# Neighbourhood attention inside a two-block network: the projection cut into sixteen like pieces, and the probabilities divided on VectorE before they are turned

## The chip, the cores and the metric

One core of one Trainium2 chip runs the whole program in one launch. The metric is the device time of that launch in microseconds; lower is better. All data is in float32; the large products are made of three passes on operands that are split into a high and a low part.

## The reference, cut to what matters

The network has two blocks. The change touches one mixer of the first block, the neighbourhood attention over 512 latent tokens (8 rows of 64) and 256 context tokens, with 16 heads of 64:

```python
q_l, k_l, v_l = jnp.split(h_lat @ w_qkv, 3, axis=-1)
q_c, k_c, v_c = jnp.split(h_ctx @ w_qkv, 3, axis=-1)
...
s_nb = s_nb + bias[None]                       # a window of 8 x 16 keys
s_cx = jnp.einsum('bchd,blhd->bhcl', q_r, k_c) # all context keys
p = jax.nn.softmax(jnp.concatenate([s_nb, s_cx], axis=-1).astype(jnp.float32), axis=-1)
...
return jnp.einsum('bhcij,bicjhd->bchd', p_nb, v_win) + jnp.einsum('bhcl,blhd->bchd', p_cx, v_c)
```

Its context output is not wanted here, only the latent one. What stands around it (gated linear attention, convolutional feed-forward nets, a second block with three branches) is not touched.

## The kernel before, in words

Each engine runs its own program in order; semaphores join them. The stage is written as one schedule, `na_turns` (L1710), which every engine walks with its own versions of five steps: `project`, `spread`, `scores`, `flip`, `values`. A step that an engine has no part in is empty.

The work is 8 pairs of heads (`tl`), and 4 blocks of 128 queries (`m`) for each, so 32 turns (`it`). The turns of one pair take the place of a period here. One turn is, in each engine's program order:

- `spread(it)`: VectorE takes the reciprocal of the two sums and makes `dg`, two diagonal 128x128 matrices with the reciprocals on them (L1925 to L1931).
- `scores(it + 1)`: TensorE makes the scores of the next turn (four products from `QT` and `KTt`, L1813); VectorE adds the bias and takes the maxima (L1915), ScalarE takes the exponentials into `Pm`, with their sums (L1898).
- two `next(bg)`: two steps of the background, the projection of the next pair.
- `flip(it)`: TensorE multiplies `Pm` by `dg`, which divides and transposes at once (L1827, eight float32 products of 128x128); VectorE copies the result from PSUM to `PT` (L1933).
- two more `next(bg)`.
- `values(it)`: TensorE multiplies `VX`, the turned values, by `PT` (L1836), and VectorE copies the result out (L1940).

The background, `project` of TensorE (L1785), makes for the next pair q (512 columns), k latent (512), v latent (512), v context (256) and k context (256), each as 8 steps of k times three passes, cut in two halves by a `yield`. Behind them come three groups of three transposes (`pe.tr`, L1808) that turn `VT` into the nine blocks of `VX`. That is sixteen `yield`s, four for each turn: turn 0 of a period has q and k latent, turn 1 v latent and v context, turn 2 k context and the first transposes, turn 3 the remaining transposes alone. ScalarE evacuates each product one step behind (L1864, L1883, L1894), and makes the high part of the next weights (`split_act`, L1854); GpSimd makes their low part (`split_pool`, L1955), in pieces of 512 columns. SyncE loads weights and biases (L1729).

PSUM banks: the scores of two turns take banks 0 to 3, the output bank 6, and the background rotates over banks 4, 5 and 7 (`banks([4, 5, 7])`, L1817): a group waits until the group three takes earlier has been evacuated. The first projection, before turn 0, runs alone with all eight banks.

Of the kernel before, what the change touches and what calls it, by code (L numbers as in the profile page):

```python
# [8 lines left out]
ALU = mybir.AluOpType  # L9
ACT = mybir.ActivationFunctionType  # L10
# [53 lines left out]
class Events:  # L64
# [6 lines left out]
    def at(self, *key):  # L71

        if not key or key[0] is None:
            return None, 0
        if not self.sem:
            return None, 0
        return self.sem[key[0]], self.count[key]
# [142 lines left out]
def program(nc, T, out, ctx):  # L220
# [178 lines left out]
    def emptied(pe, before):  # L399
        for x in before:  # L400
            pe.wait_ge(*at(*x))
# [1293 lines left out]
    VX = [naa(9 * 128).rearrange("p (c e) -> p c e", c=9) for _ in range(2)]  # L1695
    Pm = [naa(1024).rearrange("p (h t) -> p h t", h=2) for _ in range(2)]
    PT = [naa(1024).rearrange("p (h c t) -> p h c t", h=2, c=4) for _ in range(2)]
    dg = [naa(256).rearrange("p (h t) -> p h t", h=2) for _ in range(2)]
    nst = [naa(6) for _ in range(2)]
    VT = naa(TA)  # L1700
    nhh, nhl = (z[:, :].rearrange("p (k t) -> p k t", k=8) for z in NF[:2])
# [8 lines left out]
    def na_turns(project, spread, scores, flip, values):  # L1710
        run(project(0))
        scores(0)
        for it, (tl, m) in enumerate(na_work):
            if m == 0:
                bg = project(tl + 1) if tl < 7 else iter(())
            spread(it)
            if it + 1 < len(na_work):
                scores(it + 1)
            next(bg, None)
            next(bg, None)  # L1720
            flip(it)
            next(bg, None)
            next(bg, None)
            values(it)
# [4 lines left out]
    def na_sp(sp):  # L1729
        W = T["na_w_qkv"][0]  # L1730
        todo = [(p, tl) for tl in range(8) for p in ("qk", "v")]

        def fetch():
            if todo:
                p, tl = todo.pop(0)
                stream(sp, ("na" + p, tl), ("na_lo", p, tl), [(W, 0, 8, tl * 128, 128), (W, 0, 8, 1024 + tl * 128, 128)]
                       if p == "qk" else [(W, 0, 8, 2048 + tl * 128, 128)])
        for _ in range(3):
            fetch()

        def project(tl):
            fetch()
            for _ in range(6):
                yield
            fetch()
            for _ in range(10):
                yield

        def scores(it):
            if it < 3:  # L1750
                sp.after("f0")
            else:
                sp.wait_ge(*at("na_max", "n_mx", it - 3, 1))
            sp.dma(nbias[it % 3], T["na_bias"][it]).then_inc(*sp.up(f"ld_bias{it % 3}", it))
        na_turns(project, idle, scores, idle, idle)

    def na_pe(pe):
# [9 lines left out]
            pe.mm(o, wh[:, k, :], nhl[:, k, c], False, False)  # L1767
            return pe.mm(o, wl[:, k, :], nhh[:, k, c], False, k == 7)

        def qk(tl, parts):  # L1770
            for what, j, (t0, tn) in parts:
                o_ = 0 if what == "q" else 1024
                wh, wl = w8(o_, 1024), w8(2048 + o_, 1024)
                o, before = cur["rg"].take("na_made", "n_in", tl, j)
                emptied(pe, before)
                for k in range(8):
                    pe.wait_ge(*at("nl", "na", k, int(t0 == 0)))
                    t = three(o[:, 0:tn], wh, wl, slice(t0, t0 + tn), k)
                    if k == 7:
                        t.then_inc(*pe.up("na_in_full", "n_full", tl, j))  # L1780
                    if k == 3:
                        yield
                yield

        def project(tl):  # L1785
            pe.wait_ge(*at("na_lo", "qk", tl))
            yield from qk(tl, NQK[:2])
            wh, wl = w8(4096, 1024), w8(5120, 1024)
            pe.wait_ge(*at("na_lo", "v", tl))
            for s, (t0, tn) in enumerate(LC):  # L1790
                o, before = cur["rg"].take("na_made", "n_vt", tl, s)
                emptied(pe, before)
                for k in range(8):
                    pe.wait_ge(*at("nl", "na", k, s))
                    t = three(o[:, 0:tn], wh, wl, slice(t0, t0 + tn), k)
                    if k == 7:
                        t.then_inc(*pe.up("na_in_full", "nv_full", tl, s))
                    if k == 3:
                        yield
                yield  # L1800
            yield from qk(tl, NQK[2:])
            for g in range(3):
                o, before = cur["rg"].take("na_made", "n_vx", tl, g)
                emptied(pe, before)
                pe.wait_ge(*at("na_made", "n_vt", tl, 1))
                for c in range(3):
                    v = V_AT[3 * g + c]
                    t = pe.tr(o[:, c * 128:c * 128 + 128], VT[:, v:v + 128], ident)  # L1808
                t.then_inc(*pe.up("na_in_full", "nvx_full", tl, g))
                yield  # L1810
                yield

        def scores(it):  # L1813
            tl, m = na_work[it]
# [11 lines left out]

        def flip(it):  # L1827
            z = it % 2
            pe.wait_ge(*at("n_dg", it))
            for hf in range(2):  # L1830
                o = psum("n_pt", it, 1)[:, 512 * hf:512 * hf + 512]
                for c in range(4):
                    t = pe.mm(o[:, c * 128:c * 128 + 128], Pm[z][:, hf, c * 128:c * 128 + 128], dg[z][:, hf, :], True, True)
                t.then_inc(*pe.up("nt_full", it, hf))

        def values(it):  # L1836
# [14 lines left out]
    def na_act(act):  # L1851
# [9 lines left out]
        split_act("qk", 0)  # L1861
        norm_act(act, "na", LC, ada_gain(1, 0, f_col)[1], na_parts)

        def qk(tl, what, j, t0, tn):  # L1864
            yield
            act.wait_ge(*at("na_in_full", "n_full", tl, j))
            if tl >= 2:
                act.wait_ge(*at("ns_full", 4 * (tl - 2) + 3))
            act.f(QT[tl % 2] if what == "q" else KTt[tl % 2][:, t0:t0 + tn], psum("na_made", "n_in", tl, j)[:, 0:tn], ACT.Copy,
                  scale=64 ** -0.5 if what == "q" else 1.0).then_inc(*act.up("na_made", "n_in", tl, j))  # L1870
            yield

        def project(tl):
            u = tl % 2
            split_act("v", tl)
            for what, j, (t0, tn) in NQK[:2]:
                yield from qk(tl, what, j, t0, tn)
            for s, (t0, tn) in enumerate(LC):
                yield
                act.wait_ge(*at("na_in_full", "nv_full", tl, s))  # L1880
                if tl:
                    act.wait_ge(*at("na_in_full", "nvx_full", tl - 1, 2))
                act.f(VT[:, t0:t0 + tn], psum("na_made", "n_vt", tl, s)[:, 0:tn], ACT.Copy).then_inc(*act.up("na_made", "n_vt", tl, s))  # L1883
                yield
            what, j, (t0, tn) = NQK[2]
            yield from qk(tl, what, j, t0, tn)
            if tl < 7:
                split_act("qk", tl + 1)
            for g in range(3):
                yield  # L1890
                act.wait_ge(*at("na_in_full", "nvx_full", tl, g))
                if tl >= 2:
                    act.wait_ge(*at("no_full", 4 * (tl - 2) + 3))
                act.f(VX[u][:, 3 * g:3 * g + 3, :], psum("na_made", "n_vx", tl, g)[:, 0:384].rearrange("p (c e) -> p c e", c=3),  # L1894
                      ACT.Copy).then_inc(*act.up("na_made", "n_vx", tl, g))
                yield

        def scores(it):  # L1898
            z = it % 2
# [10 lines left out]
    def na_dve(dve):  # L1910
# [14 lines left out]
        def spread(it):  # L1925
            z = it % 2
            dve.wait_ge(*at("n_ex", it))
            dve.recip(nst[z][:, 4:6], nst[z][:, 4:6]).then_inc(*dve.up("n_dg"))
            if it >= 2:
                dve.wait_ge(*at("nt_full", it - 2, 1))  # L1930
            dve.tt(dg[z], bc(ident, 1, 2), bc(nst[z][:, 4:6], 2, 128), ALU.mult).then_inc(*dve.up("n_dg", it))  # L1931

        def flip(it):  # L1933
            for hf in range(2):
# [17 lines left out]
    def na_pool(pool):  # L1952
        pool.after("f0")

        def split_pool(p, tl):  # L1955
            o, n = (0, 2048) if p == "qk" else (4096, 1024)
            hi, lo = NF[2][:, o:o + n], NF[2][:, o + n:o + 2 * n]
            pool.wait_ge(*at("na_hi", p, tl))
            for c in range(0, n, 512):
                cs = slice(c, c + 512)  # L1960
                pool.tt(lo[:, cs], raw(("na" + p, tl), n)[:, cs], hi[:, cs].bitcast(F32), ALU.subtract).then_inc(
                    *(pool.up("na_lo") if c + 512 < n else pool.up("na_lo", p, tl)))
        split_pool("qk", 0)

        def project(tl):
            split_pool("v", tl)
            for _ in range(10):
                yield
            if tl < 7:
                split_pool("qk", tl + 1)  # L1970
            for _ in range(6):
                yield
        na_turns(project, idle, idle, idle, idle)
        pool.end("na")

# [1570 lines left out]
```

## Time and profile before

| | us |
|---|---|
| median of 3 runs | 4178.53 (4174.95 to 4181.67) |
| the profiled execution, its own time | 4184.53 |
| its span in the trace | 4182.5 |
| TensorE busy | 3833.2 (92% of the span) |
| VectorE, ScalarE, GpSimd busy | 1851.6, 1319.7, 459.4 |
| mean granted clock of TensorE | 0.955 |

A busy time is the union of the instructions that the profile shows on an engine; a matmul's end is modelled, and matmuls overlap, so that the rate of a run of matmuls is read from start to start. The granted clock is 1.0 at 2.4 GHz and 0.5 at 1.2 GHz.

### The profile page before, as it was taken

To read this page: it belongs to the slowest core of one execution; us is meant where nothing else is said; L and a number is where in the kernel's file an instruction comes from. 1 tells how busy PE (TensorE), PEld (TensorE's weight loads), DVE (VectorE), ACT (ScalarE), POOL (GpSimd) and SP (SyncE) were. 2 spreads that over 40 slices of the span, in tenths; PEclk is the share of its full clock that TensorE was granted. 3 is DMA by queue.
4 is the path that set the end of the run, shared out by engine and by line. 5 is a ranking of instruction groups with operands and counts; after the bars stand their busy time and mean duration, and the time that the engine had idled before them with its cause. 6 is when DMAs were issued, how large, how long until landed. Compare 5 with 4: busy or idle time off the path is not lost.

```text
span 4182.5 us, 52761 instructions
## 1 busy us (share of the span) xinstructions
PE 3833.2 (92%) x21504; PEld 2995.4 (72%) x21504; DVE 1851.6 (44%) x2839; ACT 1319.7 (32%) x1950; POOL 459.4 (11%) x379
## 2 busy tenths in 40 slices
PE   7889989999997998999888898899998898889999
PEld 3555657888885887788766666688876666767887
DVE  3556544434334344444533455543333445554333
ACT  4334333313123333323324321232233433124222
POOL 1221201000012120000211220000021122000000
PEclk9999999999998999999999999999999999999999
DMA  5223421211211322222121210233222121113322
GB/s 195 83 90 111 127 95 43 70 61 61 68 49 61 106 71 91 81 95 97 57 55 38 79 46 26 67 93 100 91 67 60 33 75 46 31 50 100 101 91 71
DMA packets 327713, 317.04 MB, mean 76 GB/s; under 512 B 8944, under 2 KB 314000, under 8 KB 327344
## 3 DMA queue, kind: packets, MB, share of 16 engines
q1 hardware_dynamic: 327472, 313.68, 24.0%
q8 instruction: 170, 2.79, 0.3%
q14 instruction: 71, 0.58, 0.0%
HBM read 311.55 MB, written 2.10 MB: 75 GB/s over the span
## 4 chain that ended last, share of the span: by engine, by line
PE 80%; DVE 11%; ACT 4%; issue 2%; POOL 1%; DMA 1%; DVEq 0%; SPq 0%; ACTq 0%; POOLq 0%
PE PS L133 79%; DVE scr L147 5%; ACT scr L143 2%; DVE scr L157 1%; DVE scr L165 1%; DVE PS L161 1%; PE PS L136 1%; ACT L143 1%; DVE NBt L157 1%; DVE scr L169 1%; POOL ring_r L147 1%; DVE scr L177 0%; ACT NBt L143 0%; DVE scr L153 0%; POOL NBt L147 0%
## 5 line engine op out<-in xcount | busy, mean ns | idle before, releaser
L133 PE MATMUL PS<-scr 128*128 128x128 f32 (+7 forms) x7124 | 659.0, 284 | 124.8 <-DVE scr L147 65.0
L133 PEld LDWEIGHTS PS<-scr 128*128 128x128 f32 (+3 forms) x7124 | 512.8, 155 | 268.7 <-issue 103.2
L133 PE MATMUL PS<-ffn_h,ffn_w 128*128 128x512 f32 (+1 forms) x3168 | 616.1, 357 | 7.9 <-DVE ffn_h L157 5.7
L133 PEld LDWEIGHTS PS<-ffn_h,ffn_w 128*128 128x128 f32 x3168 | 524.6, 189 | 100.5 <-issue 9.1
L143 ACT ACTIVATE scr<-PS 128x256 f32<-128x256 f32 (+4 forms) x405 | 187.6, 463 | 740.7 <-PE PS L133 682.2
L133 PE MATMUL PS<-h_h,ring_r 128*128 128x512 f32 (+1 forms) x976 | 357.5, 429 | 38.5 <-POOL ring_r L147 24.6
L133 PE MATMUL PS<-mlp_h,mlp_w 128*128 128x512 f32 x1536 | 361.3, 396 | 0.0
L143 ACT ACTIVATE scr<-scr 128x256 f32<-128x256 f32 (+5 forms) x392 | 194.9, 497 | 524.7 <-DVE scr L157 322.4
L133 PE MATMUL PS<-mlp_g,mlp_w 128*128 128x512 f32 x1536 | 359.7, 396 | 0.0
L133 PEld LDWEIGHTS PS<-mlp_h,mlp_w 128*128 128x128 f32 x1536 | 288.4, 188 | 70.4 <-issue 1.0
L133 PEld LDWEIGHTS PS<-mlp_g,mlp_w 128*128 128x128 f32 x1536 | 288.5, 188 | 69.9
L165 DVE COPY scr<-PS 128x512 f32<-128x512 f32 (+6 forms) x320 | 149.5, 467 | 392.4 <-PE PS L133 372.6
L133 PE MATMUL PS<-ffn_g,ffn_w 128*128 128x512 f32 (+1 forms) x1584 | 305.4, 355 | 0.0
L133 PEld LDWEIGHTS PS<-ffn_g,ffn_w 128*128 128x128 f32 x1584 | 261.1, 188 | 43.6
L147 POOL TENSOR_TENSOR NBt<-NBt 128x256 f32<-128x256 f32 (+1 forms) x70 | 80.0, 1143 | 1907.6 <-ACT NBt L143 1903.5
L147 DVE TENSOR_TENSOR scr<-scr 128x512 f32<-128x512 f32 (+3 forms) x355 | 247.7, 698 | 88.2 <-ACT scr L143 58.0
L147 DVE TENSOR_TENSOR scr<-PS,scr 128x256 f32<-128x256 f32 (+4 forms) x256 | 132.0, 515 | 302.1 <-PE PS L133 267.3
L133 PEld LDWEIGHTS PS<-h_h,ring_r 128*128 128x128 f32 (+1 forms) x976 | 193.1, 198 | 93.9 <-issue 34.3
L147 DVE TENSOR_TENSOR mlp_w<-ring,mlp_w 128x2048 fp32r<-128x2048 f32 x80 | 183.4, 2292 | 115.1 <-ACT mlp_w L143 115.1
L147 DVE TENSOR_TENSOR ffn_w<-ring,ffn_w 128x2048 fp32r<-128x2048 f32 (+1 forms) x76 | 170.0, 2237 | 135.4 <-ACT ffn_w L143 135.2
L143 ACT ACTIVATE mlp_w<-ring 128x2048 fp32r<-128x2048 f32 x80 | 153.4, 1917 | 227.8 <-PE PS L133 222.0
L147 POOL TENSOR_TENSOR ring_r<-ring,ring_r 128x512 fp32r<-128x512 f32 (+1 forms) x121 | 160.9, 1330 | 575.6 <-ACT ring_r L143 570.2
(153 smaller groups left out, 4739.6 us busy)
## 6 DMA issues: line engine op xcount, KB each, us to landing
ring<-in_ffn_w_in SPq DMA_DIRECT2D x44, 1024.0 KB, 5.0
scr<-in_ada_w SPq DMA_DIRECT2D x52, 768.0 KB, 4.8
ring<-in_w_up SPq DMA_DIRECT2D x32, 1024.0 KB, 5.5
ring<-in_w_down SPq DMA_DIRECT2D x32, 1024.0 KB, 5.3
ring<-in_w_in SPq DMA_DIRECT2D x60, 512.0 KB, 3.9
ring<-in_ffn_w_out SPq DMA_DIRECT2D x16, 1024.0 KB, 5.2
scr<-in_na_bias SPq DMA_DIRECT2D x32, 512.0 KB, 5.1
ring<-in_na_w_qkv SPq DMA_DIRECT2D x24, 512.0 KB, 4.1
```

The costliest lines, as they stand in the source:

```text
L133: return self.eng.matmul(o, lhsT=l, rhs=r, start=start, stop=stop) if self.eng else Nothing()
L136: return self.eng.transpose(o, i, idn) if self.eng else Nothing()
L143: return self.eng.activation(o, i, func, bias=bias, scale=scale, accum_out=total) if self.eng else Nothing()
L147: return self.eng.tensor_tensor(o, a, b, op) if self.eng else Nothing()
L157: return self.eng.scalar_tensor_tensor(out=o, in0=a, scalar=s, in1=b, op0=op0, op1=op1) if self.eng else Nothing()
L161: return self.eng.tensor_tensor_reduce(o, a, b, 1.0, first, op0, op1, total) if self.eng else Nothing()
L165: return self.eng.tensor_copy(o, i) if self.eng else Nothing()
L169: return self.eng.reciprocal(o, i) if self.eng else Nothing()
```

## The change

It does two things in the same stage.

One: `dg` is gone. VectorE multiplies `Pm` in place by the reciprocals, one instruction of 128x512 for each of the two heads, and TensorE turns the result by plain transposes against the identity.

Two: the background is cut anew. A period now begins with the nine transposes of the pair that is about to be used (`turned(tl - 1)`, one step), and then come q, k latent, k context, v latent and v context in 4 + 4 + 2 + 4 + 1 steps. `project(8)` exists for the transposes of the last pair. ScalarE's copies are placed anew as well: v context of a pair is copied (`values_in(tl - 1, 1)`) in the first step of the next period, and all three copies into `VX` in its second step.

```diff
@@ na_turns
             if m == 0:
-                bg = project(tl + 1) if tl < 7 else iter(())
+                bg = project(tl + 1)
@@ na_pe
-            for g in range(3):
-                o, before = cur["rg"].take("na_made", "n_vx", tl, g)
-                emptied(pe, before)
-                pe.wait_ge(*at("na_made", "n_vt", tl, 1))
...
+        def turned(tl):
+            pe.wait_ge(*at("na_made", "n_vt", tl, 1))
+            for g in range(3):
+                o, before = cur["rg"].take("na_made", "n_vx", tl, g)
+                emptied(pe, before)
+                for c in range(3):
+                    v = V_AT[3 * g + c]
+                    t = pe.tr(o[:, c * 128:c * 128 + 128], VT[:, v:v + 128], ident)
+                t.then_inc(*pe.up("na_in_full", "nvx_full", tl, g))
+
+        def project(tl):
+            if tl:
+                turned(tl - 1)
+                yield
+            if tl == 8:
+                return
+            pe.wait_ge(*at("na_lo", "qk", tl))
+            for (what, j, (t0, tn)), per in zip(NQK, (2, 2, 4)):
+                o_ = 0 if what == "q" else 1024
+                yield from product(tl, ("n_in", tl, j), ("n_full", tl, j), w8(o_, 1024), w8(2048 + o_, 1024), t0, tn, per)
+            pe.wait_ge(*at("na_lo", "v", tl))
+            for s, (t0, tn) in enumerate(LC):
+                yield from product(tl, ("n_vt", tl, s), ("nv_full", tl, s), w8(4096, 1024), w8(5120, 1024), t0, tn, (2, 8)[s])
@@ flip of na_pe
-            pe.wait_ge(*at("n_dg", it))
             for hf in range(2):
+                pe.wait_ge(*at("n_sc", it, hf))
                 o = psum("n_pt", it, 1)[:, 512 * hf:512 * hf + 512]
                 for c in range(4):
-                    t = pe.mm(o[:, c * 128:c * 128 + 128], Pm[z][:, hf, c * 128:c * 128 + 128], dg[z][:, hf, :], True, True)
+                    t = pe.tr(o[:, c * 128:c * 128 + 128], Pm[z][:, hf, c * 128:c * 128 + 128], ident)
@@ na_act
+        def values_in(tl, s):
+            t0, tn = LC[s]
+            act.wait_ge(*at("na_in_full", "nv_full", tl, s))
+            if tl:
+                act.wait_ge(*at("na_in_full", "nvx_full", tl - 1, 2))
+            act.f(VT[:, t0:t0 + tn], psum("na_made", "n_vt", tl, s)[:, 0:tn], ACT.Copy).then_inc(*act.up("na_made", "n_vt", tl, s))
+
         def project(tl):
+            if tl > 1:
+                values_in(tl - 1, 1)
+            if tl < 8:
+                split_act("v", tl)
+            if tl:
+                yield
+                for g in range(3):
+                    act.wait_ge(*at("na_in_full", "nvx_full", tl - 1, g))
...
+            for (what, j, (t0, tn)), n in zip(NQK, (4, 4, 2)):
+                yield from idles(n)
+                act.wait_ge(*at("na_in_full", "n_full", tl, j))
...
             if tl < 7:
                 split_act("qk", tl + 1)
+            yield from idles(4)
+            values_in(tl, 0)
+            yield
+            if tl == 0:
+                values_in(tl, 1)
@@ spread of na_dve
-            dve.recip(nst[z][:, 4:6], nst[z][:, 4:6]).then_inc(*dve.up("n_dg"))
-            if it >= 2:
-                dve.wait_ge(*at("nt_full", it - 2, 1))
-            dve.tt(dg[z], bc(ident, 1, 2), bc(nst[z][:, 4:6], 2, 128), ALU.mult).then_inc(*dve.up("n_dg", it))
+            dve.recip(nst[z][:, 4:6], nst[z][:, 4:6]).then_inc(*dve.up("n_sc"))
+            for hf in range(2):
+                dve.ts(Pm[z][:, hf, :], Pm[z][:, hf, :], nst[z][:, 4 + hf:5 + hf], None, ALU.mult, None).then_inc(*dve.up("n_sc", it, hf))
```

GpSimd's project idles 11 and 5 steps around `split_pool("qk", tl + 1)` where it idled 10 and 6; SyncE's is the same in other words.

## Rows read from the trace of the kernel before

**Rows 1.** The page's groups: a long run of 128x512 products, count | busy us.

```profile
L133 PE MATMUL PS<-mlp_h,mlp_w 128*128 128x512 f32 x1536 | 361.3, 396 | 0.0
```

**Rows 2.** Stretches: us, busy us of each engine, granted clock, DMA share, GB/s.

```profile
1400.20:1607.60 207.40, 197.58 (x1447) 167.72 (x1447) 81.58 (x200) 64.25 (x129) 33.73 (x26) 1.00 0.25 80
```

**Rows 3.** Chain that ended last, the stage's periods and end: start, us, what.

```profile
1358.68 34.42 PE PS L133 x240
...
1607.59 1.12 PE PS L133 x16
...
1613.37 1.11 PE PS L133 x16
...
1629.86 1.12 PE PS L133 x16
```

**Rows 4.** Timeline, end of a period: start, us, engine, what [idle before, releaser].

```profile
1435.41 0.85 PEld L133 LDWEIGHTS PS<-scr 128*64 128x64 f32 x16 [0.70 <-DVE scr L165]
...
1441.93 0.85 PEld L133 LDWEIGHTS PS<-scr 128*64 128x64 f32 x16 [1.95 <-DVE scr L165]
```

**Rows 5.** Timeline of TensorE's weight loads, a flip between two pieces of product.

```profile
1324.61 1.98 PEld L133 LDWEIGHTS PS<-scr 128*128 128x128 f32 x16
1326.51 0.19 PEld L133 LDWEIGHTS PS<-na_h,na_w 128*128 128x128 f32 x1
```

**Rows 6.** Timeline, the beginning of turn 0 of a period.

```profile
1400.18 0.85 PEld L133 LDWEIGHTS PS<-scr 128*64 128x64 f32 x16 [1.81 <-DVE scr L165]
...
1401.32 0.29 DVE L165 COPY scr<-PS 128x128 f32<-128x128 f32 x1 [1.20 <-PE PS L133]
1401.72 0.17 DVE L169 RECIPROCAL scr<-scr 128x2 f32<-128x2 f32 x1
1401.92 0.42 DVE L147 TENSOR_TENSOR scr<-KC,scr 128x256 f32<-128x256 f32 x1
1402.27 0.19 PEld L133 LDWEIGHTS PS<-na_h,na_w 128*128 128x128 f32 x1 [0.33 <-issue]
...
1402.51 0.70 DVE L161 CUSTOM_DVE_ANT_0 PS<-PS,scr 128x512 f32<-128x512 f32 x1 [0.17 <-PE PS L133]
...
1405.70 0.19 ACT L143 ACTIVATION_READ_ACCUMULATOR scr<-PS,scr 128x1 f32 x1
1405.98 1.06 ACT L143 ACTIVATE na_w<-ring 128x1024 fp32r<-128x1024 f32 x1
```

**Rows 7.** Timeline of the second block: VectorE's scaling of 128x512, and GpSimd beside it.

```profile
2427.90 0.55 DVE L153 TENSOR_SCALAR scr<-scr,SV 128x512 f32<-128x512 f32 x1
```

**Rows 8.** The same, another stretch.

```profile
3422.37 2.85 POOL L147 TENSOR_TENSOR ring_r<-ring,ring_r 128x512 fp32r<-128x512 f32 x2 [2.80 <-ACT ring_r L143]
...
3422.68 2.82 DVE L153 TENSOR_SCALAR scr<-scr,SV 128x512 f32<-128x512 f32 x2
```

**Rows 9.** Stretches as in Rows 2: two idle gaps and the 5 us behind each.

```profile
2126.70:2131.40 4.70, 0.04 (x2) 0.03 (x1) 1.82 (x5) 3.27 (x5) 2.53 (x3) 0.87 0.39 126
2131.40:2136.40 5.00, 5.00 (x12) 3.95 (x13) 0.00 (x0) 0.00 (x0) 2.55 (x2) 0.50 0.00 0
...
3173.90:3178.90 5.00, 5.00 (x15) 3.97 (x16) 0.00 (x0) 0.00 (x0) 2.51 (x2) 0.66 0.00 0
```

**Rows 10.** Timeline of ScalarE and TensorE, the stage's first turns.

```profile
1309.82 0.38 ACT L143 ACTIVATE scr<-PS 128x256 f32<-128x256 f32 x1 [2.50 <-PE PS L133]
1310.30 1.91 ACT L143 ACTIVATE na_w<-ring 128x2048 fp32r<-128x2048 f32 x1
1312.30 1.65 ACT L143 ACTIVATE scr<-PS 128x384 f32<-128x384 f32 x3
```

**Rows 11.** The same stretch, TensorE.

```profile
1309.62 1.14 PE L136 MATMUL PS<-KC,scr 128*128 128x128 f32 x9
1312.94 3.02 PE L133 MATMUL PS<-scr 64*128 64x256 f32 x16 [2.17 <-ACT scr L143]
1317.63 0.80 PE L133 MATMUL PS<-na_h,na_w 128*128 128x512 f32 x1 [1.67 <-POOL na_w L147]
```

More of the change, by code:

```diff
@@ L1697, in program @@
     PT = [naa(1024).rearrange("p (h c t) -> p h c t", h=2, c=4) for _ in range(2)]
-    dg = [naa(256).rearrange("p (h t) -> p h t", h=2) for _ in range(2)]
     nst = [naa(6) for _ in range(2)]
@@ L1742, in project @@
             fetch()
-            for _ in range(6):
-                yield
+            yield from idles(6)
             fetch()
-            for _ in range(10):
-                yield
+            yield from idles(10)
         def scores(it):
@@ L1768, in three, with product @@
             return pe.mm(o, wl[:, k, :], nhh[:, k, c], False, k == 7)
[L1770 to L1774, printed above, removed]
-                emptied(pe, before)
[L1776 to L1801, printed above, removed]
+        def product(tl, name, full, wh, wl, t0, tn, per):
+            o, before = cur["rg"].take("na_made", *name)
+            emptied(pe, before)
+            for k in range(8):
+                pe.wait_ge(*at("nl", "na", k, int(t0 == 0)))
+                t = three(o[:, 0:tn], wh, wl, slice(t0, t0 + tn), k)
+                if k == 7:
+                    t.then_inc(*pe.up("na_in_full", *full))
+                if k % per == per - 1:
+                    yield
+        def turned(tl):
+            pe.wait_ge(*at("na_made", "n_vt", tl, 1))
             for g in range(3):
@@ L1809, in project @@
                 t.then_inc(*pe.up("na_in_full", "nvx_full", tl, g))
+        def project(tl):
+            if tl:
+                turned(tl - 1)
                 yield
-                yield
+            if tl == 8:
[7 more added lines that the diff above has]
+                yield from product(tl, ("n_vt", tl, s), ("nv_full", tl, s), w8(4096, 1024), w8(5120, 1024), t0, tn, (2, 8)[s])
         def scores(it):
@@ L1862, in na_act @@
         norm_act(act, "na", LC, ada_gain(1, 0, f_col)[1], na_parts)
[L1864 to L1871, printed above, removed]
@@ L1873, in project @@
-        def project(tl):
[L1874 to L1878, printed above, removed]
-                yield
[L1880 to L1883, printed above, removed]
-                yield
-            what, j, (t0, tn) = NQK[2]
-            yield from qk(tl, what, j, t0, tn)
+        def values_in(tl, s):
[4 more added lines that the diff above has]
+            act.f(VT[:, t0:t0 + tn], psum("na_made", "n_vt", tl, s)[:, 0:tn], ACT.Copy).then_inc(*act.up("na_made", "n_vt", tl, s))
@@ new lines, in project @@
+        def project(tl):
+            if tl > 1:
[3 more added lines that the diff above has]
+            if tl:
+                yield
+                for g in range(3):
+                    act.wait_ge(*at("na_in_full", "nvx_full", tl - 1, g))
+                    if tl >= 3:
+                        act.wait_ge(*at("no_full", 4 * (tl - 3) + 3))
+                    act.f(VX[(tl - 1) % 2][:, 3 * g:3 * g + 3, :], psum("na_made", "n_vx", tl - 1, g)[:, 0:384].rearrange("p (c e) -> p c e", c=3),
+                          ACT.Copy).then_inc(*act.up("na_made", "n_vx", tl - 1, g))
+            if tl == 8:
+                yield
+                return
+            for (what, j, (t0, tn)), n in zip(NQK, (4, 4, 2)):
+                yield from idles(n)
+                act.wait_ge(*at("na_in_full", "n_full", tl, j))
+                if tl >= 2:
+                    act.wait_ge(*at("ns_full", 4 * (tl - 2) + 3))
+                act.f(QT[tl % 2] if what == "q" else KTt[tl % 2][:, t0:t0 + tn], psum("na_made", "n_in", tl, j)[:, 0:tn], ACT.Copy,
+                      scale=64 ** -0.5 if what == "q" else 1.0).then_inc(*act.up("na_made", "n_in", tl, j))
@@ L1887, in project @@
             if tl < 7:
                 split_act("qk", tl + 1)
-            for g in range(3):
[L1890 to L1896, printed above, removed]
+            yield from idles(4)
@@ L1965, in project @@
         def project(tl):
+            if tl == 8:
+                return
             split_pool("v", tl)
-            for _ in range(10):
-                yield
+            yield from idles(11)
             if tl < 7:
                 split_pool("qk", tl + 1)
-            for _ in range(6):
-                yield
+            yield from idles(5)
         na_turns(project, idle, idle, idle, idle)
```

## Prediction

> **What bounds the kernel now.** I read the page first. TensorE is busy for 92% of the span, so time is won only by giving it less to do or by closing its gaps; in a long run it starts a 128x512 product every 0.235 us (361.3 / 1536) [rows 1]. Then the stretches of the stage: the reader should see TensorE with 197.58 of 207.4 us busy at a granted clock of 1.00, and no other engine above 82 us [rows 2]. Then the chain of waits, which gives the period: it hands over to TensorE at values(3), 1358.68, and stands at values(27) at 1607.59, so six pairs of heads take 248.91 us, 41.49 each [rows 3]. From there to values(31) at 1629.86 the last pair has no background and takes 22.27 us. Last the timeline of a period's end: TensorE stands still before values of turn 2 (0.70 us) and of turn 3 (1.95), because VectorE still copies the flipped block [rows 4]. One place has 2.65 us; I take 2.5 as the mean, since the next period's last gap is 1.81 [rows 6].
>
> **The change part by part.**
>
> *The flips.* A flip now is 16 weight loads (a float32 product counts twice) and lasts from 1324.61 to the next load at 1326.51, 1.90 us [rows 5]. A plain transpose costs one load and one matmul: nine take 1.14 us with the tail of the last [rows 11], 0.12 each, so eight are 0.96. Saved: 0.94 us in a turn, 3.8 in a period.
>
> *VectorE's part.* `dg` cost 0.42 us [rows 6]. In its place come two instructions of 128x512 from SBUF with one scalar for each partition. The trace has that form: 0.55 us alone [rows 7], but 1.41 each while GpSimd works (two in 2.82, beside GpSimd's 2.85) [rows 8]. I take 0.55 in turns 0 to 2, where GpSimd has nothing or has finished, and 1.41 in turn 3, into which the weights' low part falls. A turn of TensorE will be over 8 us and VectorE's work in it about 5.3, or 7 in turn 3, so the load itself is hidden. In turn 3 the flip is released 4.6 us behind the start of values and TensorE comes to it at 4.8: just covered; uncovered it costs up to 1.4 us a period. Each flip has one wait more; at 0.04 us, the chain's smallest issue step, 32 of them are 1.3.
>
> *The sixteen pieces.* The products stay the same; what moves is where they lie. Turn 3, which had only transposes, gets 2 + 2 pieces, so both waits of [rows 4] go: 2.5 us.
>
> *The new wait.* The transposes now open the period, and wait for v context to be copied into `VT`. That copy is ScalarE's first background step of the new period, and in ScalarE's program it stands behind `scores(it + 1)`, the exponentials of the turn whose scores TensorE has only just made. The engine works in order, so it is a chain; I count from the start of values of the old period's last turn. TensorE: values and scores, 2.09 (1400.18 to 1402.27) [rows 6]. VectorE: copy and reciprocal as before, the scalings from 1.74 (where `dg` began) to 2.90, then bias and maxima. From their start to the end of the exponentials before were 3.38 us (1402.51 to 1405.89) [rows 6], so 6.28. The copy of 128x256 is 0.38 [rows 10], two hand-overs 0.1: the transposes start at 6.76. TensorE could have gone on at 2.09, so it idles 4.7 us once a period, and behind the waiting transposes everything of TensorE is queued: q, flip, values. No semaphore asks for this order; program order does. Then ScalarE makes the high part of the v weights, 1.06 [rows 6], before it evacuates the first transposes, 0.55 [rows 10]; the first piece of q needs that bank. It starts at 8.4 where the transposes end at 7.9: 0.5 us more.
>
> *A period at full clock*: 41.5 - 3.8 - 2.5 + 4.7 + 0.5 = 40.4. Six times -1.1 is -6.5 us. The saved flips are all but eaten by one gap.
>
> *The clock.* The trace has seven gaps of TensorE of 4.0 to 4.7 us outside this stage that begin at full clock, and behind each the granted clock is at half. Two of them are in the rows: the 5 us behind have 0.50 and 0.66 [rows 9]; the others have 0.66, 0.61, 0.50, 0.55 and 0.50 over their 5 us. At 1.2 GHz, 5 us took 12 products, 0.42 each [rows 9] against 0.235 [rows 1]. Their mean clock is 0.57, so some 4.3 to 5 us at the low level. I take 5.0, since three of the seven were still low at the end; that is 2.75 us of work, so 2.25 lost, of which the slow transposes absorb the 0.4 to 0.5 us wait for the bank: 1.85 a period, 11.1 in six. A gap that left the clock up would cost 0; low clock for 3 us more costs 1.3 more (the part of it that is lost is 1 - 0.235 / 0.42).
>
> A rule of the Trainium skill speaks against this change here. TensorE: Matmul & The Clock Gate, "Part 4: PE-mode transpose", says that a transpose does not count as a busy array for the clock. No stretch of this trace shows transposes alone for long enough to tell. By that rule, the 17 transposes right behind the gap would not help the clock to rise; without it the sum stays as it is.
>
> *The start of the stage.* Before, scores(0) stood behind the copies of the first transposes and a weight split, until 1312.9, and q of the next pair behind GpSimd's split, until 1317.63 [rows 10, 11]. Now context k is done before v, so those splits lie under the products; only v context's copy (to 1310.2) holds scores(0). But TensorE then runs out after its transposes at 1313, since ScalarE has the exponentials of turns 0 and 1, the v split and the copy ahead of q's bank: 1313.1 (maxima of turn 0), +1.6, two scalings and the reciprocal 1.4, +3.4 (maxima and exponentials), +1.1, +0.55 = 1321.2. One piece of q and the flip at low clock (2.6 + 1.5), two pieces (2.8): values(0) at 1328.2. Turns 1 to 3 hold twelve steps, the worth of 78 products of 512 columns, 18.3 us at 0.235, and three times 2.09 + 0.96: values(3) at 1355.7, against 1358.68 [rows 3]. So -3.0 us.
>
> *The last pair.* Without a background each turn is VectorE's chain. Turn 0 was 5.78 us (1607.59 to 1613.37) [rows 3]. Now: transposes at 6.76 to 7.9, flip, VectorE's copies, values at 10.0, and 1.2 more at low clock: 11.2. The other three grow by what VectorE has more, 1.16 - 0.42 less the slack before the maxima: 0.6. Together 5.4 + 1.8 = +7.2.
>
> *The sum*: -3.0 - 6.5 + 11.1 + 7.2 + 1.3 = +10.1 us. The profiled execution has 4184.5 us of its own (span 4182.5); the median is 4178.5, 6.0 lower. The differences are taken over to the median: 4188.6.
>
> **The rivals.**
>
> 1. *The clock stays up* through the gaps. For it: TensorE is dense before and after, and gaps of 1.81 and 1.95 us there leave the clock at 1.00 [rows 2, 4, 6]. Against: all seven gaps of this size. Without 11.1 and 1.2: -2.2 us, 4176.3, no change.
>
> 2. *The clock stays low longer*, because the transposes do not lift it. For it: both the step behind the gap and the flip are transposes. Against: some thirty q, score and value products lie between. 3 us more each time, six times 1.3, and 1 in the tail: +18.9, 4197.4. The rule of the Trainium skill cited above points this way.
>
> 3. *VectorE and GpSimd collide in turn 3 on the path.* [rows 8] is its price; the cover is 0.2 us. If ScalarE's split comes a little later or each scaling waits for a whole GpSimd piece twice: 1.4 in each of six periods, +18.5, 4197.
>
> 4. *The other side: there is no new gap.* If the copy of v context were done before the exponentials, the period would be 35.2 us, and six of them alone -38; with the start, the extra waits and four last turns that each grow by 0.6 it is -37.3, 4141. It decides as soon as the gap is under about 3.6 us and leaves the clock up. Only a wrong reading of ScalarE's order would make it so.
>
> **How the numbers follow.** This kernel's runs differ by 0.16%, so 0.2%, 8.4 us, is about what a measurement can tell. Chances: the forecast 0.50, its own range +4 to +15 (the width is 4 to 6 us of low clock); it lies on both sides of 8.4, 0.17 below and 0.33 above. Rival 1 0.20, rival 2 0.16, rival 3 0.08, rival 4 0.06. Slower: 0.33 + 0.16 + 0.08 = 0.57. Same: 0.17 + 0.19 = 0.36. Faster: 0.06 + 0.01 = 0.07. Rival 4 may be left out of the range; it reaches from rival 1 with a little noise, 4174, to beyond rival 2, 4202.
>
> **What would show it.** Flips of eight transposes at about 0.96 us and no row with `dg`. TensorE's waits in turns 2 and 3 gone. Before the first transpose of every period an idle TensorE of 4.7 us, released by ScalarE's copy of 128x256; if it is under 3 us, the chain was misread. A granted clock below 1.00 in the stage, about 0.94. Turns of the last pair of 6.3 us. Scalings of 0.55 us, in turn 3 of 1.4. The prediction is wrong if the clock stays at 1.00, or if the flips do not get shorter.

## The result, and the profile after

| | before | changed |
|---|---|---|
| median | 4180.95 us (8 runs) | 4190.17 us (8 runs) |
| ratio, 95% interval | | 1.0024 (1.0013 to 1.0035) |
| span of the profile | 4182.5 us | 4186.4 us |
| mean granted clock | 0.955 | 0.952 |

The changed kernel is slower by 9.2 us, a little more than the 0.2% (8.4 us) that a measurement can tell. A second timing of it (below) gave 1.0034 (1.0021 to 1.0047), +16.9 us between the medians; +10.1 was forecast.

The two spans are only 3.9 us apart, yet inside the stage the profile shows 14.4 us more. The first product of the stage starts 5.6 us earlier, though nothing ahead of it was changed. So a single span is a poor measure here, and I compare the stage with itself. The timeline of TensorE's weight loads gives its marks: the first product, values(3), values(27), values(31).

```profile
1264.82 0.29 PEld L133 LDWEIGHTS PS<-na_h,na_w 128*128 128x128 f32 x1 [5.70 <-POOL na_w L147]
...
1352.03 0.85 PEld L133 LDWEIGHTS PS<-scr 128*64 128x64 f32 x16
...
1608.46 0.85 PEld L133 LDWEIGHTS PS<-scr 128*64 128x64 f32 x16
...
1638.71 1.36 PEld L133 LDWEIGHTS PS<-scr 128*64 128x64 f32 x14 [1.19 <-DVE scr L165]
```

Six periods take 256.43 us, 42.74 each, against 41.49, and the last pair 30.25 against 22.27 [rows 3]. The mark that [rows 3] lacks is the first product of before; from there to values(3) were 88.3 us, now 87.2.

```profile
1270.39 0.29 PEld L133 LDWEIGHTS PS<-na_h,na_w 128*128 128x128 f32 x1 [5.70 <-POOL na_w L147]
```

Next the beginning of turn 0 of a period, from the timeline of all engines; [rows 6] is the same place before.

```profile
1394.37 0.85 PEld L133 LDWEIGHTS PS<-scr 128*64 128x64 f32 x16
...
1396.11 1.01 DVE L153 TENSOR_SCALAR scr<-scr 128x512 f32<-128x512 f32 x2
1397.29 0.70 DVE L161 CUSTOM_DVE_ANT_0 PS<-PS,scr 128x512 f32<-128x512 f32 x1 [0.17 <-DVE scr L153]
...
1400.47 0.19 ACT L143 ACTIVATION_READ_ACCUMULATOR scr<-PS,scr 128x1 f32 x1
1400.76 0.38 ACT L143 ACTIVATE scr<-PS 128x256 f32<-128x256 f32 x1
...
1401.20 2.18 PE L136 MATMUL PS<-KC,scr 128*128 128x128 f32 x9 [4.67 <-ACT scr L143]
1401.23 1.06 ACT L143 ACTIVATE na_w<-ring 128x1024 fp32r<-128x1024 f32 x1
...
1402.40 1.66 ACT L143 ACTIVATE scr<-PS 128x384 f32<-128x384 f32 x3
1403.01 0.29 PEld L133 LDWEIGHTS PS<-na_h,na_w 128*128 128x128 f32 x1
```

The reader should see the chain as it was foretold. The scalings begin 1.74 us behind values, ScalarE's copy of v context comes only behind the exponentials, and TensorE has idled 4.67 us when its nine transposes begin. They last 2.18 us, at a granted clock of 0.50; at 1.00 nine of them take 1.20 (e5, below). The waits add the seven gaps up, and the stretches show the clock: the six periods, and the 5 us behind two of the gaps.

```profile
PEld PS L136 <- ACT scr L143: 35.5, 7, 5.1
PE PS L136 <- ACT scr L143: 32.7, 7, 4.7
```

```profile
1352.20:1608.60 256.40, 228.40 (x1544) 187.96 (x1544) 118.24 (x264) 77.46 (x155) 41.66 (x32) 0.94 0.25 82
1401.20:1406.20 5.00, 5.00 (x18) 4.28 (x19) 0.00 (x0) 2.53 (x4) 2.54 (x2) 0.50 0.00 1
1444.80:1449.80 5.00, 5.00 (x25) 4.47 (x24) 0.65 (x1) 2.24 (x4) 2.55 (x2) 0.69 0.06 11
```

Against [rows 2], the clock of the periods is 0.94 in place of 1.00. A flip is now eight transposes in about a microsecond, and beside GpSimd the two scalings of turn 3 take 2.44 us (timeline, turn 3 of a period):

```profile
1428.67 5.51 POOL L147 TENSOR_TENSOR na_w<-ring,na_w 128x512 fp32r<-128x512 f32 x4 [23.67 <-ACT na_w L143]
1429.21 2.44 DVE L153 TENSOR_SCALAR scr<-scr 128x512 f32<-128x512 f32 x2
1432.19 1.02 PEld L136 LDWEIGHTS PS<-KC,scr 128*128 128x128 f32 x8
```

They end at 1431.65, and the flip starts behind two pieces of product at 1432.19: covered, with half a microsecond to spare.

### The profile page after: what moved, and what is told of

Its sections match the earlier page's. It is cut to its first block, busy times and chain, and to the rows that moved or that the text cites. A ratio compares the mean times of both kernels' runs of the same rounds, so it can differ in the third digit from the quotient of the medians.

```text
span 4186.4 us, 52282 instructions
## 1 busy us (share of the span) xinstructions
PE 3812.3 (91%) x21248; PEld 2968.6 (71%) x21248; DVE 1878.5 (45%) x2871; ACT 1319.9 (32%) x1950; POOL 459.4 (11%) x379
## 4 chain that ended last, share of the span: by engine, by line
PE 79%; DVE 11%; ACT 5%; issue 2%; DMA 1%; POOL 1%; SPq 0%; DVEq 0%; ACTq 0%; POOLq 0%
PE PS L133 77%; DVE scr L147 4%; ACT scr L143 3%; PE PS L136 2%; DVE scr L157 1%; DVE PS L161 1%; ACT L143 1%; DVE scr L165 1%; POOL ring_r L147 1%; ACT NBt L143 1%; DVE NBt L157 1%; DVE scr L169 1%; DVE scr L153 1%; DVE scr L177 0%; POOL NBt L147 0%
## 5 line engine op out<-in xcount | busy, mean ns | idle before, releaser
L133 PE MATMUL PS<-scr 128*32 128x32 f32 (+11 forms) x6612 | 596.1, 285 | 108.2 <-DVE scr L147 63.6
L133 PEld LDWEIGHTS PS<-scr 128*32 128x32 f32 (+4 forms) x6612 | 451.4, 153 | 251.6 <-issue 112.0
```

Source lines behind the costliest of these rows:

```text
L133: return self.eng.matmul(o, lhsT=l, rhs=r, start=start, stop=stop) if self.eng else Nothing()
```

## The experiments

Ratios are to the kernel before, timed beside each on the same chip. "Period" is one pair of heads, values(3) to values(27) divided by six.

| run | what | ratio (interval) | median less before, us | period, us | clock in the periods |
|---|---|---|---|---|---|
| changed | both halves | 1.0024 (1.0013 to 1.0035) | +9.2 | 42.7 | 0.94 |
| e9 | the same again | 1.0034 (1.0021 to 1.0047) | +16.9 | 42.7 | 0.94 |
| e1 | transposes, old order | 1.0044 (1.0029 to 1.0059) | +21.0 | 43.7 | 0.93 |
| e2 | new order, old flips | 1.0087 (1.0073 to 1.0101) | +36.4 | 45.5 | 0.95 |
| e3 | v context copied early | 1.0037 (1.0023 to 1.0052) | +17.0 | 43.2 | 0.93 |
| e4 | q ahead of the transposes | 0.9927 (0.9915 to 0.9940) | -28.3 | 36.1 | 1.00 |
| e5 | products in the gap | 1.0005 (0.9996 to 1.0015) | +1.5 | 41.5 | 1.00 |
| e6 | transposes in the gap | 1.0008 (0.9997 to 1.0019) | +3.8 | 41.5 | 1.00 |
| e7 | e1, less work for GpSimd | 0.9983 (0.9975 to 0.9992) | -5.8 | 40.5 | 0.96 |
| e8 | e4, last pair mended | 0.9914 (0.9900 to 0.9927) | -34.7 | 36.1 | 1.00 |

### e5 and e6: what the clock costs

```diff
         def turned(tl):
-            pe.wait_ge(*at("na_made", "n_vt", tl, 1))
             for g in range(3):
                 o, before = cur["rg"].take("na_made", "n_vx", tl, g)
                 emptied(pe, before)
+                if g == 0 and tl:
+                    for _ in range(19):
+                        pe.mm(o[:, 384:512], ident, ident, True, True)
+                pe.wait_ge(*at("na_made", "n_vt", tl, 1))
```

e6 has the same edit, with 38 transposes of the identity in place of the 19 products.

> The changed kernel, with 19 float32 products of 128x128 (identity by identity, into a part of a free bank that nothing reads) put into the gap at the head of each period, ahead of the wait for the copy of v context. They last about 4.3 us, a little less than the gap, so they delay nothing. It prices the clock alone. My theory: the clock stays at 1.00 and turn 0 of each period takes about 13.5 us instead of 14.6 to 15.7; a period of 40.9 to 41.3 against 42.74; the whole 10 to 13 us faster than the changed kernel, about level with before. The rival (the gap costs only its own length): no difference to the changed kernel.

> As the kernel with products in the gap, but the filling is 38 plain transposes of 128x128, about 4.5 us. It asks whether transposes hold the clock up. If they do not count as work for the clock, as the rule says that I weighed in the prediction, the clock falls as in the changed kernel, the period is 42.7 or longer and nothing is won; if they count, it is as with the products: a period of about 41.1 and 10 to 13 us faster than the changed kernel. I hold the second for a little likelier (0.55).

First the filled gap of e5 in the timeline of TensorE, then the stretch of its six periods.

```profile
1398.01 4.51 PE L133 MATMUL PS<-KC 128*128 128x128 f32 x38
...
1402.74 1.20 PE L136 MATMUL PS<-KC,scr 128*128 128x128 f32 x9 [0.23 <-ACT scr L143]
...
1404.60 0.47 PE L133 MATMUL PS<-na_h,na_w 128*128 128x512 f32 x1 [0.65 <-ACT scr L143]
```

```profile
1354.97:1603.79 248.82, 243.59 (x1776) 203.30 (x1774) 118.21 (x264) 77.52 (x155) 41.77 (x32) 1.00 0.26 85
```

And e6, the loads of its transposes and the stretch of its periods.

```profile
1392.18 4.13 PEld L136 LDWEIGHTS PS<-KC 128*128 128x128 f32 x38 [0.33 <-issue]
...
1396.92 0.97 PEld L136 LDWEIGHTS PS<-KC,scr 128*128 128x128 f32 x9 [0.60 <-ACT scr L143]
```

```profile
1348.73:1597.51 248.78, 242.72 (x1772) 202.23 (x1774) 118.21 (x264) 77.51 (x155) 41.74 (x32) 1.00 0.26 85
```

The chain at the head of the period is untouched, and work that nobody needs makes each period 1.27 us shorter (41.47 against 42.74). That is the clock alone, 7.6 us over six periods; all of it lies in turn 0, which takes 13.85 us, and turns 1 to 3 are as in the changed kernel to 0.01 us. The last pair takes 27.73 us in e5 against 30.25, so the clock costs 2.5 us more there. The period without the fall is 41.5, as long as before: the gap eats all that the flips and the closed waits win. It is also a little longer than I expected (40.9 to 41.3 for e5, 41.1 for e6). The median of e5 is 1.5 us above that of before, the changed kernel's 9.2 and 16.9; the filling is worth 8 to 15 us by the medians, where 10 to 13 were expected. e6 says that plain transposes hold the clock up as well as products do.

### e3: is the late copy the whole gap?

```diff
         def project(tl):
-            if tl > 1:
-                values_in(tl - 1, 1)
...
             values_in(tl, 0)
+            values_in(tl, 1)
             yield
-            if tl == 0:
-                values_in(tl, 1)
```

> The changed kernel, with ScalarE's copy of v context moved one step up, to the last step of the period it belongs to, ahead of the exponentials. My theory: the transposes then start right behind the scores, at 2.1 us, but the first piece of q needs the bank of the first transposes, whose copy stands behind the same exponentials and the weight split: it starts at about 7.6 to 8.0. The gap moves behind the transposes and shrinks only from 4.67 to about 4.3 us; the clock still falls; a period of about 42 us (changed: 42.74), the kernel 0 to 8 us faster than the changed one. The rival (the copy of v context is the whole of the gap): no gap over 2 us, clock 1.00, a period of about 36 us, 40 us faster than the changed kernel.

TensorE's weight loads at the head of a period:

```profile
1397.02 0.97 PEld L136 LDWEIGHTS PS<-KC,scr 128*128 128x128 f32 x9 [0.33 <-issue]
1403.09 0.29 PEld L133 LDWEIGHTS PS<-na_h,na_w 128*128 128x128 f32 x1 [5.10 <-issue]
```

The transposes no longer wait, and the gap has only moved behind them: q needs the bank of the first transposes, whose copy is behind the exponentials. It did not even shrink (4.9 us between matmuls, 4.3 expected), and the period is 0.4 us longer than the changed one, where 0.7 less was expected: the granted clock was 0.50 over the whole 5 us behind four of its six gaps, and behind three of six in the changed kernel. The median is 17.0 us above before, so not the 0 to 8 us better than the changed kernel that I expected. The rival that the copy is the whole gap falls. In the changed kernel two waits lie one behind the other on ScalarE, and taking the first away shows the second.

### e4 and e8: an order that leaves no gap

In e4 TensorE's background is: q (2 steps), transposes (1), k latent (4), k context (2), v latent (2, an empty step, 2), v context (2). ScalarE copies q and then `VX` in the third step. The part for TensorE that matters, where `piece(n, per)` makes the nth of q, k latent and k context:

```diff
         def project(tl):
...
+            if tl < 8:
+                pe.wait_ge(*at("na_lo", "qk", tl))
+                yield from piece(0, 4)
+            else:
+                yield from idles(2)
             if tl:
                 turned(tl - 1)
...
             if tl == 8:
                 return
-            pe.wait_ge(*at("na_lo", "qk", tl))
...
+            yield from piece(1, 2)
+            yield from piece(2, 4)
             pe.wait_ge(*at("na_lo", "v", tl))
...
```

> Both halves of the change, but q of the next pair in two steps ahead of the transposes, and v context in two steps at the end (k and v stay in quarters). My theory: q (5.5 us) covers the exponentials and the copy, the transposes find v context copied; only about 0.5 us of waits are left at the head of a period, the clock stays at 1.00, a period takes about 36 us against 41.49 of before and 42.74 of the changed kernel; the whole about 30 us faster than before. The rival (a hidden cost of the transposes or the scaling takes the saving): a period above 40 us although no gap is left.

The head of a period of e4 in the timeline, and the stretch of its six periods:

```profile
1387.43 0.19 PEld L133 LDWEIGHTS PS<-na_h,na_w 128*128 128x128 f32 x1 [0.33 <-issue]
...
1391.73 0.39 ACT L143 ACTIVATE scr<-PS 128x256 f32<-128x256 f32 x1
...
1392.78 2.00 PEld L136 LDWEIGHTS PS<-KC,scr 128*128 128x128 f32 x17
...
1394.95 0.19 PEld L133 LDWEIGHTS PS<-na_h,na_w 128*128 128x128 f32 x1 [0.16 <-ACT scr L143]
```

```profile
1349.27:1565.93 216.66, 216.66 (x1545) 178.12 (x1544) 119.67 (x264) 78.00 (x156) 41.72 (x32) 1.00 0.30 98
```

q covers the exponentials, and the copy of v context (1391.73) is over before flip and transposes start at 1392.78. By the profile TensorE is busy all through the six periods, at the full clock. The period is 36.11 us against 36 expected, and the median is 28.3 us below before against 30 expected.

e8 adds to it:

```diff
@@ TensorE: tl == 8 has no idle steps ahead of turned(7)
-            else:
-                yield from idles(2)
@@ ScalarE: neither has it any ahead of the copies into VX
-            if tl > 1:
+            if 1 < tl < 8:
                 values_in(tl - 1, 1)
...
             values_in(tl, 0)
+            if tl == 7:
+                values_in(tl, 1)
```

> The version with q ahead of the transposes, and the last pair mended: v context of pair 7 is copied in the last step of the period before, and the last transposes are the first background step. The first turn of the last pair should take about 7.5 to 8 us instead of 9.18, its TensorE gap shrinks from 3.4 us to under 2.5; in all 1 to 3 us less than that version's 4150, within what the timing can tell; if the first turn of the last pair does not get shorter, the copies into VX behind the exponentials hold it and not the transposes.

The last pair's first turn fell from 9.18 to 8.18 us, but it became one dense block (transposes and flip together) and then a longer gap, as its loads show; 3.4 us had been expected to become under 2.5.

```profile
1561.71 1.84 PEld L136 LDWEIGHTS PS<-KC,scr 128*128 128x128 f32 x17 [0.33 <-issue]
1567.80 1.37 PEld L133 LDWEIGHTS PS<-scr 128*64 128x64 f32 x16 [4.25 <-issue]
```

That part of the expectation failed: the gap grew. The other three turns took 20.3 us against 19.7, at much the same granted clock (0.68 and 0.67), and why is not traced; the pair took 28.5 us against 28.9. The intervals of the two ratios overlap, so the 7 us between the medians of e4 and e8 are not shown to be a gain. Both beat both kernels; e8 has the lowest median.

### e1, e2 and e7: the halves alone

e1 is the change to `spread` and `flip` without the rest; e2 is the rest without it.

> The first half of the change alone: plain transposes and scaling on VectorE, with the old order of the background. My theory (the transposes are the gain, the new order makes the gap): each flip lasts 0.96 us instead of 1.90, the flips of turns 0 to 2 win about 0.94 each, turn 3 is VectorE's chain and loses 0.6 to 1.5 by the longer scaling; a period of about 40 us against 41.49, no gap of 4.7 us, clock 1.00 in the stage; the last pair's turns 6.3 us. Whole kernel 5 to 8 us faster than before. The rival (the longer work of VectorE is what makes the changed kernel slow): a period of 42 us or more and a time above that of before.

> The second half alone: the new order of the background, with dg and the old products in the flips. My theory: the gap at the head of each period stays, shorter by what VectorE has less (0.42 instead of about 1.0 us), so 4.1 us, and the clock falls behind it; each period has 3.8 us more of flips than the changed kernel: about 45.9 us against 41.49, and the kernel about 27 us slower than before. The rival (the order as such is good, the scaling is at fault): a period at or below 41.5 and no loss.

e2 came out as expected by period (45.5 against 45.9) and 9 us dearer by median; of its 36.4 us the profile has 30.4 inside the stage. e1 missed by its sign: 5 to 8 us less than before were expected, 21.0 more were measured. Its turn 3 in the timeline, and a stretch of five periods:

```profile
1443.61 5.43 POOL L147 TENSOR_TENSOR na_w<-ring,na_w 128x512 fp32r<-128x512 f32 x4 [25.67 <-ACT na_w L143]
...
1443.73 2.84 DVE L153 TENSOR_SCALAR scr<-scr 128x512 f32<-128x512 f32 x2
...
1450.71 1.58 PEld L133 LDWEIGHTS PS<-scr 128*64 128x64 f32 x16 [3.34 <-DVE scr L165]
```

```profile
1363.10:1583.61 220.51, 194.24 (x1287) 157.71 (x1289) 101.94 (x220) 66.14 (x131) 38.84 (x30) 0.93 0.26 83
```

The five periods take 44.1 us each; in the sixth GpSimd has no split to make, and its turn 3 takes 6.32 us.

In the old order nothing covers turn 3. The scalings are on the chain, and they run beside GpSimd's split at 1.42 us each. Turn 3 went from 6.32 to 8.72 us, its gap from 1.81 us [rows 6] to 3.34 by the loads, and that gap takes the clock down: turn 0 rose from 14.99 to between 16.3 and 16.9, although its flip is shorter. e7 makes GpSimd's part small, and leaves seven eighths of the low part of the q and k weights stale:

```diff
         def split_pool(p, tl):
...
+            w = 64 if p == "qk" and tl else 512
             for c in range(0, n, 512):
-                cs = slice(c, c + 512)
+                cs = slice(c, c + w)
```

> The first half alone again (plain transposes, old order), but from the second pair on GpSimd makes the low part of only one eighth of the q and k weights (64 of each 512 columns), so the rest of the low part is stale and the result changes; everything else stays. It asks what made the first half alone 21 us slower. My theory now: in the old order the scalings of turn 3 run beside GpSimd's split and take 1.43 us each instead of 0.50; turn 3 then is 8.72 instead of about 6.9 us, its gap of 3.1 us takes the clock down and turn 0 is 16.3 to 16.9 us instead of 14.1. Without the collision: scalings of 0.50 to 0.8 us in all turns, turn 3 of 6.6 to 7.0 us, a gap under 2 us, the clock at 1.00, turn 0 of about 14.1 us, a period of about 39.5 us against 44.0; the whole kernel about 8 us faster than before. The rival (the chain is long because of VectorE's two more instructions, whoever works beside it): turn 3 stays above 8 us.

```profile
1390.51 1.71 POOL L147 TENSOR_TENSOR na_w<-ring,na_w 128x64 fp32r<-128x64 f32 x4 [25.85 <-ACT na_w L143]
1390.62 1.01 DVE L153 TENSOR_SCALAR scr<-scr 128x512 f32<-128x512 f32 x2
...
1395.19 0.85 PEld L133 LDWEIGHTS PS<-scr 128*64 128x64 f32 x16 [2.72 <-DVE scr L165]
```

The scalings are back at 0.50 us and turn 3 at 6.31. The collision is what turned the first half's saving into a loss. But I had expected the gap under 2 us, the clock at 1.00 and a period of 39.5: the gap is still 2.72 us by the loads, and behind six of the seven the clock still fell, so turn 0 was 14.1 us once and about 15.7 otherwise, and the period is 40.5. Nor do the 5.8 us by which e7 is faster than before belong to the first half alone: the edit shortens GpSimd's split at the start of the stage too, where values(3) now comes 83.4 us behind the first product, against 88.3.

### e9: the changed kernel again

> The changed kernel once more as a control, for a second profile and a second ratio: the same gap of 4.67 us in seven periods, a stage within 2 us of the first profile's, and a median 5 to 15 us above that of before.

The gap of 4.67 us came back seven times, six periods took 256.1 us, and turn 0 alternated between 14.5 and 15.6 as in the first profile. From its 30.2 us for the last pair to its period it repeats; what differs between the runs lies outside the stage, and the median, 16.9 us above that of before, is 2 beyond the upper end that I gave.

## Why the prediction was right, and where its terms were off

The mechanism is the one that was forecast: a gap made by ScalarE's program order that eats the flips' saving, a clock that falls behind it, and a longer last pair. That the number came so near the first median is in part luck, as the terms show.

- *The saved flips.* Forecast 0.94 us a turn. e1 against before: turn 1 takes 11.50 where it took 12.41, 0.91. Right.
- *The scalings.* Forecast 0.55 and, beside GpSimd, 1.41; they took 0.50 and 1.22 (2.44 / 2). The half microsecond of cover in turn 3 held, so rival 3 did not come about in the new order. Its price is real: e1 pays it, e7 shows it.
- *The new wait.* Forecast 4.7 us, measured 4.67 seven times, at the place and by the chain that the prediction gave. Behind it, the wait for q's bank was put at 0.5; with the gap filled, e5 shows 0.65 between matmuls (0.86 by the loads). e3 shows that this second wait is nearly as long as the first when the first is gone.
- *A period at full clock.* Forecast 40.4, shown by e5 as 41.5. This is the term that was mis-sized: by +1.1 us a period, 6.4 in all. Half of it is the waits of before. I read them off the weight loads, as 2.5 us, but some 0.35 us lie between the loads ahead of values also where TensorE waits for no one (first row below, turn 0 of before). By the matmuls TensorE idled 11.85 us in the six periods (second row, 248.91 less 237.06), so 1.97 us a period was all that could be won:

```profile
1373.67 0.85 PEld L133 LDWEIGHTS PS<-scr 128*64 128x64 f32 x16 [0.35 <-issue]
```

```profile
1358.68:1607.59 248.91, 237.06 (x1735) 201.26 (x1735) 97.97 (x240) 77.48 (x155) 41.56 (x32) 1.00 0.25 82
```

  The flips saved 3.6 us, not 3.8, and the two new waits are 5.3, not 5.2. With these the sum is 41.5 - 3.6 - 2.0 + 5.3 = 41.2; the last 0.3 us I cannot give a place.
- *The clock.* Forecast 1.85 us a period, measured 1.27 by e5. The forecast took 5 us of low clock behind every gap; it was that long behind every second one (0.50 over 5 us) and shorter behind the others (0.69). Over six periods 7.6 in place of 11.1; in the last pair 2.5 in place of 1.2. The two errors stand against each other, 6.4 less 3.5, so the six periods came out at +7.5 for a forecast of +4.6.
- *The start.* Forecast -3.0, measured -1.1 (87.2 less 88.3). I made no experiment on it, but the traces place 1.25 of the 1.9 us between them in the first projection, which has the same products in another order: before, the last of them starts 38.99 us behind the first, now 40.24, and the granted clock is 0.74 and 0.68 (rows below, before and then changed).

```profile
1270.39:1309.38 38.99, 29.16 (x118) 21.92 (x119) 18.54 (x26) 13.71 (x18) 2.54 (x2) 0.74 0.22 68
1264.82:1305.06 40.24, 31.04 (x119) 23.10 (x119) 18.58 (x26) 15.64 (x19) 7.72 (x6) 0.68 0.21 66
```

  The other profiles fall into the same two kinds, and not by the order: e1, in the old order, has 40.2 us at 0.68, and e2, in the new one, 39.0 at 0.74. So this part is not the change's; what sets it is not shown, nor is the cause of the other 0.6 us.
- *The last pair.* Forecast +7.2, measured +8.0 (30.25 less 22.27). The near agreement is partly luck. The first turn grew by 5.7 us for a forecast of 5.4; the other three by 0.6, 1.7 and nothing for 0.6 each. The 1.7 is a turn at low clock: it took 7.43 us, and 6.31 in e5.
- *The sum* was +10.1 (with 1.3 for the extra waits, which no run shows by themselves); the stage's own is -1.1 + 7.5 + 8.0 = +14.4; the medians say +9.2 and +16.9. The sign is right, and both medians lie in the forecast's range, which went from -4.5 to +23.5, but only the first lies in the narrower +4 to +15. That the first is within a microsecond of the forecast is luck: the profile of the same kernel has 14.4 us more in the stage, and about 10 less outside it.
- *The rivals.* Rival 1, clock up: refuted by the first profile, and priced by e5. Rival 2, the clock stays low longer because transposes do not lift it: refuted by the first profile, since the low clock cost 1.27 us a period, less than the 1.85 of the forecast and not 1.3 more. The Trainium skill (TensorE: Matmul & The Clock Gate, "Part 4: PE-mode transpose") says that a transpose does not count as a busy array for the clock. e6 does not agree: 38 of them in the gap kept the clock at 1.00 as float32 products did, and the measurement decides. Whether transposes alone would lift a clock that is down no run tests. Rival 4, no new gap: refuted in the changed kernel, and e4 shows what it would have been worth: periods of 36.1 us, not 35.2.

## What to carry to other kernels

When a step is moved, ask not only which semaphore it waits for but what stands ahead of its maker in that engine's program: here a copy of 0.38 us came 4.67 us late because it stood behind exponentials, and behind it waited a second one. Put the work that depends on nothing (q) at the place where the others are at their longest chain. And price a gap with what comes behind it: the changed kernel and e1 both had the saving of 0.9 us in each flip, and both lost until the gaps were gone.

## What the runs showed of the hardware

- Plain transposes kept the granted clock at 1.00 over a stretch of 4.1 us with nothing else (38 loads, e6), with nine more transposes behind them.
- A gap of TensorE of 2.72 us by the loads was enough for the clock to fall in six of seven cases (e7); with one of 3.34 it fell in all six (e1), and behind e1's seventh, of 2.71, it stayed up for 5 us. Gaps of 1.8 to 1.95 us by the loads [rows 4, 6] left it at 1.00 in the kernel before [rows 2].
- The length of a gap alone does not tell. In the last pair of e7, where TensorE has no background between its gaps, the clock fell again behind gaps of 2.13, 2.00 and 1.94 us by the loads (the 5 us behind each):

```profile
1604.05:1609.05 5.00, 4.79 (x32) 3.58 (x32) 3.11 (x9) 0.03 (x1) 0.00 (x0) 0.66 0.72 227
1610.63:1615.63 5.00, 4.78 (x32) 3.42 (x32) 3.34 (x10) 0.29 (x1) 0.00 (x0) 0.66 0.00 0
1616.94:1621.94 5.00, 3.06 (x24) 2.42 (x24) 2.81 (x6) 0.00 (x0) 0.00 (x0) 0.68 0.00 0
```

- A scaling of 128x512 on VectorE, from SBUF to SBUF with one scalar a partition, took 0.50 us alone and 1.42 beside GpSimd's subtractions of 128x512 (e1); beside subtractions of 128x64 it took 0.50 again (e7).
